# Up projection of a ConvFFN: another order of block products, other banks, another engine for one half

**Trace summary.** The page is one execution under the profiler, slowest core; times in us unless marked ns, Lnnn a source line. Parts: engine busy times, 40 slices in busy tenths (PEclk is TensorE's granted clock), DMA queues, the critical chain, the costliest instruction groups (busy, mean ns, idle before and its releaser), DMA issues. The chain is left out here.

```text
span 984.4 us, 19132 instructions
## 1 busy us (share of the span) xinstructions
PE 960.6 (98%) x7470; PEld 845.5 (86%) x7470; DVE 600.7 (61%) x1030; ACT 424.0 (43%) x851; POOL 276.2 (28%) x412
## 2 busy tenths in 40 slices
PE   6999999999999999999999999999999999999997
PEld 4888787779999989999888788899999999777775
DVE  5455125436356887876127588798888888533235
ACT  5333323432543333333224366565566556433313
POOL 1102003144171344445201006235653650000200
PEclk9999999999999999999999999999999999999999
DMA  7534445555697677678834357678887882444853
GB/s 290 201 128 159 170 167 181 183 171 172 249 307 252 223 229 236 191 237 268 285 108 160 122 176 246 149 206 214 219 219 209 218 207 88 171 160 151 299 182 120
DMA packets 55750, 195.03 MB, mean 198 GB/s; under 512 B 8312, under 2 KB 14904, under 8 KB 54128
## 3 DMA queue, kind: packets, MB, share of 16 engines
q1 hardware_dynamic: 32336, 130.17, 39.0%
q0 software_dynamic: 23040, 63.07, 23.1%
q10 hardware_dynamic: 288, 0.59, 0.2%
HBM read 181.57 MB, written 56.27 MB: 242 GB/s over the span
## 5 line engine op out<-in xcount | busy, mean ns | idle before, releaser
L2370 DVE TENSOR_TENSOR wlo<-wraw,whi 128x1024 fp32r<-128x1024 f32 x94 | 114.8, 1221 | 258.9 <-ACT whi L1053 258.7
L1053 ACT ACTIVATE whi<-wraw 128x1024 fp32r<-128x1024 f32 x94 | 99.7, 1060 | 299.8 <-PE bank L1675 185.5
L1673 PE MATMUL bank<-whi,T1h 128*128 128x512 f32 (+1 forms) x288 | 113.5, 394 | 0.1
L1760 PE MATMUL bank<-T1h,whi 128*128 128x272 f32 x384 | 113.4, 295 | 0.0
L1766 PE MATMUL bank<-T1h,wlo 128*128 128x272 f32 x384 | 111.0, 289 | 0.0
L1765 PE MATMUL bank<-T1l,whi 128*128 128x272 f32 x384 | 110.4, 287 | 0.0
L1675 PE MATMUL bank<-whi,T1l 128*128 128x512 f32 (+1 forms) x288 | 109.9, 382 | 0.0
L1674 PE MATMUL bank<-wlo,T1h 128*128 128x512 f32 (+1 forms) x288 | 109.9, 381 | 0.0
L1760 PEld LDWEIGHTS bank<-T1h,whi 128*128 128x128 f32 x384 | 72.3, 188 | 4.8 <-issue 4.5
L1765 PEld LDWEIGHTS bank<-T1l,whi 128*128 128x128 f32 x384 | 72.4, 189 | 0.0
L1766 PEld LDWEIGHTS bank<-T1h,wlo 128*128 128x128 f32 x384 | 72.2, 188 | 0.0
(11 more groups left out here) (367 smaller groups left out, 2594.2 us busy)
## 6 DMA issues: line engine op xcount, KB each, us to landing
wraw<-in_weights SPq DMA_DIRECT2D x102, 512.0 KB, 4.4
out_s_kv_g<-in_cache_kv_g SPq DMA_DIRECT2D x64, 511.0 KB
qbc<-sample_queries POOLq DMA_DIRECT2D x48, 256.0 KB, 4.9
s_raw<-in_weights SPq DMA_DIRECT2D x38, 256.0 KB, 3.7
g_raw<-in_weights SPq DMA_DIRECT2D x19, 512.0 KB, 6.2
s_raw<-in_weights POOLq DMA_DIRECT2D x38, 256.0 KB, 7.1
kvk<-in_cache_kv_g POOLq DMA_DIRECT2D x32, 256.0 KB, 3.9
kvv<-in_cache_kv_g POOLq DMA_DIRECT2D x16, 512.0 KB, 8.4
```

Source lines behind the costliest of these rows:

```text
L1053: nc.scalar.activation(w_halves(s)[0], w_source(s), ACT.Copy).then_inc(w_hi, 1)
L1673: one = mm(P[i][:, 0:w], xh, Wh, start=st, stop=False)
L1760: one = mm(dst, Wh, Th[:, k, c], start=k == 0, stop=False)
L2370: v.tensor_tensor(lo, w_source(s), hi.bitcast(F), ALU.subtract).then_inc(w_lo, 1)
```

**Timings so far.**

| What | Before |
|---|---|
| Time, median of 3 runs | 987.57 us (986.95 to 987.87) |
| Profiled execution: time, span | 986.23 us, 984.4 us |
| TensorE (PE) busy | 960.6 us, 98% |
| VectorE (DVE) busy | 600.7 us, 61% |
| ScalarE (ACT) busy | 424.0 us, 43% |
| GpSimd (POOL) busy | 276.2 us, 28% |
| Granted TensorE clock | 0.999 of full speed |

**Reference program.**

```python
def conv_ffn(h, conv_state, w_ffn_up, conv_w, conv_b, w_ffn_down):
    u = h @ w_ffn_up                                   # 1024 -> 2 * 2816
    ext = jnp.concatenate([conv_state.astype(u.dtype), u], axis=1)
    c = conv_b + sum(conv_w[i] * ext[:, i:i + T] for i in range(CONV_W))   # CONV_W = 3
    g, val = c[..., :D_FF], c[..., D_FF:]
    f = (jax.nn.gelu(g, approximate=True) * val) @ w_ffn_down
    return f, ext[:, -(CONV_W - 1):]
```

**Modification.** The block products of a turn come in the order 6, 7, 5, 1 (of the next turn), 3, 4, 2 (of the next turn) instead of 6, 5, 7, 1, 4, 3, 2. Product 7 opens `bank_c`, products 5 and 3 add to `bank_a`, product 4 adds to `bank_c`. The second half of the gate tile is then in `bank_a` whole, and ScalarE copies it out in two copies (`gate_second`); the first half of the value tile is joined by VectorE from `bank_c` and qq (`value_first`). Convolution taps, the copies of the tails and the numbering go gate first, value second; `gelu(n - 1)` stands ahead of `keep_third(n)`. Some waits and the trigger of `load_v_low` are renamed accordingly. Helpers with the same edit of a product number or a tile number are left out.

```diff
@@ -89,7 +89,7 @@
     order = [(NPLAIN, 1), (NPLAIN, 2)]
     for n in range(NPLAIN, FT):
         nxt = n + 1 < FT
-        order += [(n, 6), (n, 5), (n, 7)] + [(n + 1, 1)] * nxt + [(n, 4), (n, 3)] + [(n + 1, 2)] * nxt
+        order += [(n, 6), (n, 7), (n, 5)] + [(n + 1, 1)] * nxt + [(n, 3), (n, 4)] + [(n + 1, 2)] * nxt
     return order
 
 
...
@@ -587,7 +587,7 @@
 
     def conv_no(n, j):
 
-        return 2 * n + 2 - j
+        return 2 * n + 1 + j
 
     def pair_set(n):
 
...
@@ -736,7 +736,7 @@
             sp.wait_ge(product, PRODUCT_NO[n, 2])
             sp.wait_ge(s24_made, 2 * pair_no(n))
             load_g(n + 2)
-            sp.wait_ge(product, PRODUCT_NO[n, 7])
+            sp.wait_ge(product, PRODUCT_NO[n, 5])
             if n + 3 < FT:
                 load_v_low(n + 3)
             sp.wait_ge(product, PRODUCT_NO[n, 4])
...
@@ -967,7 +967,7 @@
 
         def conv_heads(n):
 
-            for j in (1, 0):
+            for j in (0, 1):
                 tile = n + FT * j
                 if n >= 3:
                     pool.wait_ge(conv_done, conv_no(n - 3, j))
...
@@ -1508,7 +1508,7 @@
             e = pair_set(n)
             act.wait_ge(sum_in[sum_set(n)], 2 * sum_count(n))
             if n >= NPLAIN + 2:
-                act.wait_ge(product, PRODUCT_NO[n - 2, 7])
+                act.wait_ge(product, PRODUCT_NO[n - 2, 5])
             elif e:
                 act.wait_ge(w_used, S_UP + 2 * NPLAIN)
             nc.scalar.activation(s13_high[e][:], s13_raw[sum_set(n)][:], ACT.Copy).then_inc(s13_hi, 1)
...
@@ -1533,21 +1533,23 @@
         def keep_second(n):
 
             act.wait_ge(product, PRODUCT_NO[n, 6])
-            act.wait_ge(u_two[0], n)
+            act.wait_ge(u_one[1], n)
             nc.scalar.activation(qq[:], P[bank_a(n)][:, 0:HALF], ACT.Copy).then_inc(q_ready, 1)
 
         def keep_third(n):
 
-            act.wait_ge(product, PRODUCT_NO[n, 7])
+            act.wait_ge(product, PRODUCT_NO[n, 5])
             act.wait_ge(u_two[1], n)
-            nc.scalar.activation(rr[:], P[bank_a(n)][:, 0:HALF], ACT.Copy, scale=-1.0).then_inc(r_neg, 1)
-
-        def value_first(n):
-
-            act.wait_ge(product, PRODUCT_NO[n, 4])
-            act.wait_ge(conv_done, conv_no(n - 3, 1))
-            act.wait_ge(tail_done, conv_no(n - 3, 1))
-            nc.scalar.activation(ubs[:, n % 3, 1, 2:2 + HALF], P[bank_a(n)][:, 0:HALF], ACT.Copy, scale=-1.0).then_inc(u_one[1], 1)
+            nc.scalar.activation(rr[:], P[bank_a(n)][:, 0:HALF], ACT.Copy).then_inc(h_kept, 1)
+
+        def gate_second(n):
+
+            b = P[bank_a(n)]
+            act.wait_ge(product, PRODUCT_NO[n, 3])
+            act.wait_ge(conv_done, conv_no(n - 3, 0))
+            act.wait_ge(tail_done, conv_no(n - 3, 0))
+            nc.scalar.activation(ubs[:, n % 3, 0, 2 + HALF:2 + SEQ], b[:, 0:SEQ - HALF], ACT.Copy)
+            nc.scalar.activation(u_samples(n, 0)[:, :, 2:6], by_tokens(b[:, SEQ - HALF:HALF]), ACT.Copy).then_inc(u_two[0], 1)
 
         def f_high(n):
 
...
@@ -1568,8 +1570,8 @@
         w_split(S_UP + 2)
         columns(0, 1)
         w_split(S_UP + 3)
+        first_tap(0, 0)
         first_tap(0, 1)
-        first_tap(0, 0)
         operand_hi(1, t3raw, t3hi)
         operand_hi(2, t1raw, t1hi)
         columns(1, 0)
...
@@ -1580,31 +1582,31 @@
         w_split(S_UP + 5)
         gate_hi(3)
         sums_13_hi(3)
+        first_tap(1, 0)
         first_tap(1, 1)
-        first_tap(1, 0)
         columns(2, 0)
         sums_24_hi(3)
         gelu(1)
+        first_tap(2, 0)
         columns(2, 1)
-        first_tap(2, 1)
         keep_first(3)
         gate_hi(4)
         for n in range(NPLAIN, FT):
-            first_tap(n - 1, 0)
+            first_tap(n - 1, 1)
             keep_second(n)
             if n + 1 < FT:
                 sums_13_hi(n + 1)
             else:
                 w_split(S_DN + 1)
                 f_high(2)
+            gelu(n - 1)
             keep_third(n)
-            gelu(n - 1)
             if n + 2 < FT and n > NPLAIN:
                 gate_hi(n + 2)
             elif n == NPLAIN:
                 gate_hi(5)
             else:
-                act.wait_ge(product, PRODUCT_NO[FT - 2, 7])
+                act.wait_ge(product, PRODUCT_NO[FT - 2, 5])
                 if n == FT - 2:
                     act.sem_inc(w_hi, NSKIP)
                     w_split(S_DN)
...
@@ -1616,9 +1618,9 @@
                 f_high(1)
             elif n == FT - 1:
                 f_high(3)
-            value_first(n)
-            first_tap(n, 1)
-        first_tap(FT - 1, 0)
+            gate_second(n)
+            first_tap(n, 0)
+        first_tap(FT - 1, 1)
         gelu(FT - 1)
 
         first, n = BLOCKS[BLK_DN][:2]
...
@@ -2259,7 +2261,7 @@
             e = pair_set(n)
             pe.wait_ge(g_lo, pair_no(n))
             if n >= NPLAIN + 2:
-                pe.wait_ge(u_one[1], n - 1)
+                pe.wait_ge(u_two[0], n - 1)
             elif e:
                 pe.wait_ge(u_one[0], NPLAIN)
             three_passes(P[bank_a(n)], True, g_hi_[e], g_lo_[e], 0, lambda k: T1h[:, k, first_half], lambda k: T1l[:, k, first_half])
...
@@ -2275,53 +2277,51 @@
 
             e = pair_set(n)
             pe.wait_ge(s24_lo, pair_no(n))
-            pe.wait_ge(t_lo, 2)
+            pe.wait_ge(t_lo, 3)
             pe.wait_ge(s1_ready, pair_no(n))
             three_passes(P[bank_a(n)], False, s24_high[e], s24_low[e], 0, lambda k: t2hi[:, k, :], lambda k: t2lo[:, k, :])
 
-        def product_5(n):
+        def product_7(n):
 
             e = pair_set(n)
             pe.wait_ge(s13_lo, pair_no(n))
-            pe.wait_ge(t_lo, 3)
             if n >= NPLAIN + 2:
-                pe.wait_ge(u_two[0], n - 1)
+                pe.wait_ge(u_one[1], n - 1)
             elif e:
                 pe.wait_ge(u_two[1], NPLAIN)
-            three_passes(P[bank_c(n)], True, *sums_13(n, 1), 0, lambda k: t1hi[:, k, :], lambda k: t1lo[:, k, :])
-
-        def product_7(n):
-
-            e = pair_set(n)
+            three_passes(P[bank_c(n)], True, *sums_13(n, 0), 0, lambda k: t3hi[:, k, :], lambda k: t3lo[:, k, :])
+
+        def product_5(n):
+
             pe.wait_ge(q_ready, pair_no(n))
-            three_passes(P[bank_a(n)], False, *sums_13(n, 0), 0, lambda k: t3hi[:, k, :], lambda k: t3lo[:, k, :])
+            three_passes(P[bank_a(n)], False, *sums_13(n, 1), 0, lambda k: t1hi[:, k, :], lambda k: t1lo[:, k, :])
 
         def product_4(n):
 
             e = pair_set(n)
             pe.wait_ge(vh_in[e], set_count(n))
             pe.wait_ge(t_raw, 6)
-            pe.wait_ge(r_neg, pair_no(n))
+            pe.wait_ge(u_two[1], n + 1)
             for k in range(4):
-                last = mm(P[bank_a(n)][:, 0:HALF], v_high[e][:, 128 * k:128 * k + 128], t4raw[:, k, :], start=False, stop=k == 3, skip_group_check=True)
+                last = mm(P[bank_c(n)][:, 0:HALF], v_high[e][:, 128 * k:128 * k + 128], t4raw[:, k, :], start=False, stop=k == 3, skip_group_check=True)
             last.then_inc(product, 1)
 
         def product_3(n):
 
             e = pair_set(n)
-            pe.wait_ge(u_two[1], n + 1)
-            three_passes(P[bank_c(n)], False, s24_high[e], s24_low[e], 512, lambda k: T1h[:, 4 + k, second_half], lambda k: T1l[:, 4 + k, second_half])
+            pe.wait_ge(h_kept, pair_no(n))
+            three_passes(P[bank_a(n)], False, s24_high[e], s24_low[e], 512, lambda k: T1h[:, 4 + k, second_half], lambda k: T1l[:, 4 + k, second_half])
 
         product_1(NPLAIN)
         product_2(NPLAIN)
         for n in range(NPLAIN, FT):
             product_6(n)
+            product_7(n)
             product_5(n)
-            product_7(n)
             if n + 1 < FT:
                 product_1(n + 1)
+            product_3(n)
             product_4(n)
-            product_3(n)
             if n + 1 < FT:
                 product_2(n + 1)
         pe.wait_ge(product, len(PRODUCTS))
...
@@ -2857,17 +2857,17 @@
 
         def conv(n):
 
+            second_tap(n, 0)
             second_tap(n, 1)
-            second_tap(n, 0)
+            third_tap(n, 0)
             third_tap(n, 1)
-            third_tap(n, 0)
 
         def f_product(n):
 
             if n >= 13:
                 dve.wait_ge(x2_moved, 16 * TILES)
             dve.wait_ge(gelu_done, n + 1)
-            dve.wait_ge(conv_done, conv_no(n, 0))
+            dve.wait_ge(conv_done, conv_no(n, 1))
             v.tensor_tensor(fR[n][:], cbs[:, n % 2, 0, :], cbs[:, n % 2, 1, :], ALU.mult).then_inc(f_done, 1)
 
         def f_low(n):
...
@@ -2957,24 +2957,22 @@
             dve.wait_ge(tail_done, conv_no(n - 3, 0))
             v.tensor_tensor(ubs[:, n % 3, 0, 2:2 + HALF], P[6][:, 0:HALF], s1[:], ALU.add).then_inc(u_one[0], 1)
 
-        def gate_second(n):
+        def value_first(n):
+
+            dve.wait_ge(product, PRODUCT_NO[n, 4])
+            dve.wait_ge(q_ready, pair_no(n))
```

(31 more changed lines are left out.)

**Predicted.** TensorE was taken to set the pace, capping the gain at about 2.9 us. The start's +0.6 - 0.9 = -0.3 us and late gate weights' near 1 us in all gave 988.2 us, range 986.2 to 993.5.

**After the run.** Run time went up by 0.62%.

The changed kernel takes 993.79 us, the median of five runs (992.02 to 995.28), against 987.87 us for the kernel before in the same session (986.95 to 988.23). The ratio is 1.0062, with a 95% interval from 1.0048 to 1.0076: it is slower by about 5.9 us.

The account below looks back on a forecast made before the run.

Parts of the forecast that it names:

- the size of this wait: Seventeen turns, TensorE behind late gate weights: some tenths of a microsecond in some turns, near 1 us in all.
- the late transfers: Each turn: value weights' load and cache move go out about 1.6 us later, right ahead of the gate weights' load.
- a slack of 0.94 us: In a turn: s_low ends at 708.00, the product that needs it starts at 708.94, 0.94 us to spare.
- some tenths of a microsecond in some turns: Turns of the up projection: loss if gate weights land too late, near 1 us in all.
- the strongest way to a slower kernel: Gate load queues 1.6 us behind the cache move, 0.7 us beyond slack in most of 17 turns: some 6 us, 993.5 us.
- A slower kernel: Whole kernel: chance 0.35 of slower, against 0.58 for within 0.2% and 0.07 for faster by over 0.2%.
- The sum at the start: Filling of the loop: +0.6 us lost and 0.9 us won, giving -0.3 us.
- 0.9 us won: Filling of the loop: one convolution tap moved earlier brings the copy to s1 sooner, worth up to 0.9 us.
- 0.6 us lost: Filling of the loop: GELU (0.66 us) now stands before the copy to rr, about 0.6 us lost.
- bounded at about 2.9 us: Nineteen turns: TensorE waited for other engines only 1.9 + 1.0 = 2.9 us, which caps the gain.
- The change of work on VectorE and ScalarE: Per turn: VectorE one subtraction for two additions, ScalarE one more small copy; waits should stay hidden.

**Why the prediction was wrong.**

**The main cause.** The changed order delays product 4, and with it the issue of a 511 KB cache move. The move now stands 1.14 us ahead of the gate weights' load in SyncE's queue, where it stood 2.64 us ahead. The gate weights land 7.4 us after their issue instead of 6.3 (medians; the latest 9.0 instead of 7.3). The splits behind them finish late, the last of them s_low (the low part of the sums of weights that product 6 takes), and TensorE waits: the seventeen turns behind the first took 190.99 us instead of 185.63. The old kernel with nothing but the value weights' load and the cache move issued later took 992.7 us against 987.83, and its seventeen turns 191.66 us. The changed kernel with the move alone issued earlier took 989.57 us, and its turns 184.71. The move right behind the gate load did as well for the turns, 184.67 us.

**The step that failed: the size of this wait.** The prediction named the late transfers, the load that they would delay, and a slack of 0.94 us between the end of s_low and the product that needs it. But it put "some tenths of a microsecond in some turns", near 1 us in all, into its sum, without working it out. It forecast 988.2 us; 993.79 us were measured, 0.3 us above its range. The seventeen turns lost 5.36 us. The slack was read from one turn, in which the gate weights took about the median time to land. In the kernel before the landings already spread from 4.7 to 7.3 us around a median of 6.3. In sixteen turns there s_low ended from 0.05 to 1.4 us ahead of the next weight load, in six of them at most 0.34 us, and in two TensorE's weight loads already waited for it (0.6 us in all). A shift of 1.1 us then stops the weight loads in nine of the turns, by up to 1.7 us, 5.8 us in all. The slack had to be taken from the latest landings, not from a typical one.

**The side that was given as the strongest way to a slower kernel had the mechanism right.** It said that the gate load queues the whole 1.6 us behind the cache move, 0.7 us beyond its slack in most of 17 turns, that about half of each delay is made up in the next turn, and that this costs some 6 us, 993.5 us in all. The move did go out 1.5 us closer to the gate load, but the landing moved by 1.1 us, nine turns stalled, with turns without a stall between them, and the turns lost 5.36 us. That 993.5 lies so near to the 993.79 measured is luck in part, as the long first turn (below) is not in it. A slower kernel got a chance of 0.35; yet in the kernel before ScalarE already waited for gate weights in eleven turns, 12.7 us in all (29.5 us in fourteen turns after), so this load had little room to spare.

**The sum at the start came out with the wrong sign.** Forecast for the filling of the loop: 0.9 us won, as the copy to s1 comes sooner, and 0.6 us lost, as GELU stands ahead of the copy to rr: -0.3 us. In the trace the won part is there: from the first matmul of the stage's first product 1 to its product 6 the kernel before took 631.02 - 626.83 = 4.19 us and the changed one 631.51 - 628.49 = 3.02 us. (It is not there each time: with the move right behind the gate load this took 3.72 us, and with the move early and GELU behind the copy 4.09 us.) But the first turn gave it back: ScalarE then waits for a load, and the copy to rr, for which TensorE waits, stands behind that in its order. ScalarE's timeline in the changed kernel:

```profile
638.81 1.06 ACT L1514 ACTIVATE s_high<-s_raw 128x1024 fp32r<-128x1024 f32 x1 [5.18 <-DMA s_raw<-in_weights]
639.77 0.65 ACT L1489 ACTIVATE c<-c 128x560 f32<-128x560 f32 x1
640.34 0.38 ACT L1543 ACTIVATE rr<-bank 128x272 f32<-128x272 f32 x1
```

and in the kernel before:

```profile
637.18 1.06 ACT L1514 ACTIVATE s_high<-s_raw 128x1024 fp32r<-128x1024 f32 x1 [3.99 <-DMA s_raw<-in_weights]
638.14 0.38 ACT L1543 ACTIVATE rr<-bank 128x272 f32<-128x272 f32 x1
```

Counted from the start of product 6, the split that waits for the load ran at 638.81 - 631.51 = 7.30 us instead of 637.18 - 631.02 = 6.16 us: TensorE came 1.17 us sooner, and waited 1.14 us more for the same transfer, whose split started at the same time after the stage's first matmul in both (637.18 - 626.83 = 10.35 us and 638.81 - 628.49 = 10.32 us). GELU ahead of the copy added 0.57 us (640.34 - 638.81 = 1.53 us instead of 0.96). The wait behind rr so grew from 1.4 to 3.0 us, and after it TensorE's granted clock fell (last section), to which the rest, 15.55 - 12.55 - (3.03 - 1.36) = 1.3 us, is put down. In all the first turn took 15.55 us instead of 12.55; less the 1.17 us won, the start cost 1.8 us. It stayed long with the move early (16.16 us) and with the move behind the gate load (16.65 us): from the first product 1 to the first turn's end these two took 2.4 and 3.6 us more than the kernel before, and their seventeen turns 0.9 and 1.0 us less. That leaves 1.5 and 2.7 us, where by the medians they stayed 1.7 and 2.2 us above it. How the loss at the start divides is read from single traces and not shown by a run: GELU put back behind the copy shortened the longest wait to 2.5 us, but the time did not move measurably (993.97 us).

**What was right.** The gain was bounded at about 2.9 us, as TensorE had no more waits behind other engines to lose; no run came out faster than the kernel before beyond its interval. The change of work on VectorE and ScalarE cost nothing that the runs can tell: with the cache move early and GELU put back the kernel took 987.67 us, against 987.83 us before, a ratio of 0.9997 (0.9985 to 1.0010), with the new banks, products and copies all in place.

**What to carry to other kernels.**

When an order of work changes, list the transfers whose triggers move, and look at what each then stands ahead of in its queue: a transfer that nobody waits for (here a cache move) belongs behind the one that ends the next wait, or well ahead of it. Take the slack of a load from its latest landings and from the idle time that an engine already spends on it, not from one turn. A wait removed at the head of a pipeline pays only if the next transfer is ready; in the first turn here the same time was waited there.

**What was not expected of the hardware.**

The clock. After the 3.03 us wait in the first turn of the changed kernel the granted clock was 0.53 of full speed on average from 640.50 to 644.00 us, that is, mostly 1.2 GHz instead of 2.4, although TensorE was busy by then; matmuls started 0.23 us apart instead of 0.13 for three-pass products, and at 644.00 us it was back at 1.00. Ahead of the wait TensorE had been without a gap from 628.49 us on. In the kernel before, a wait of 1.36 us at the same place left the clock at 1.00, and in the old kernel with late loads so did one of 1.7 us. All five kernels with the new order of products show a mean clock of 0.88 to 0.90 in their first turn, though the longest wait there was only 2.5 us with GELU behind the copy, and 1.9 us with the move early as well (with one of 0.9 us some 8 us ahead). With the move behind the gate load the clock was still at 1.00 for about a microsecond after the wait and fell then. What decides it stays open here. The Trainium skill, on its page "TensorE: Matmul & The Clock Gate" (section "Part 1: The HAM clock gate"), lists these two levels in its table of states, and says that the level is set by how busy the array has been recently. The trace agrees with the levels: 0.53 on average in this stretch, and 1.00 behind it.

A stretch of the lower clock also fell into an earlier part of the changed kernel's profiled execution, 350.5 to 354.5 us, in a part that the change does not touch:

```profile
350.50:354.50 4.00, 4.00 (x22) 4.00 (x22) 3.83 (x7) 1.11 (x4) 1.42 (x2) 0.60 0.59 179
```

The kernel before ran this stretch at 1.00; the changed kernel with GELU behind the copy did too. By the start of the stage, 628.49 us instead of 626.83, the profiled execution was 1.66 us behind.

The queue. With the cache move 1.14 us ahead the gate load took 7.4 us to land, with the move right behind it 5.2 us, at nearly the same bytes in the turns (201 GB/s for 190.99 us and 205 GB/s for 184.67 us). The Trainium skill, on its page "DMA: Bandwidth & Descriptors" (section "Queues, rings and completion order"), says that SyncE (SP) owns one ring on each of the sixteen DMA engines, and that on each of them descriptors are consumed in ring order. These two runs agree with it.
